# Sixteen gathers in a row, or in fours between weight splits: a new fill plan for a two-layer hybrid decoder step

**Profiler page.** How to read it: one execution, slowest core, us unless ns; L and a number is a source line. 1 busy time by engine, 2 the same in 40 slices (tenths; PEclk the granted TensorE clock), 3 DMA queues, 4 the chain that set the end, 5 groups by cost and what they waited for, 6 DMA issues and landing times.

```text
span 3193.2 us, 55835 instructions
## 1 busy us (share of the span) xinstructions
PE 2778.3 (87%) x21122; PEld 2654.9 (83%) x21122; DVE 1350.7 (42%) x2542; ACT 947.2 (30%) x1732; POOL 1286.7 (40%) x1077
## 2 busy tenths in 40 slices
PE   8899788789958779999998997887997776998997
PEld 7899687768957779899998997777797776998997
DVE  3269365403243443243413884553134334431434
ACT  4222222212222243233422223221223223322432
POOL 5345233644422423244453552237444223332442
PEclk9999799899978889999999998888998778899998
DMA  5323322552611433233343333126434115232332
GB/s 188 109 88 115 131 76 64 168 172 89 205 45 51 141 105 86 84 96 92 90 132 96 106 118 124 60 66 200 154 106 168 53 53 179 63 98 87 90 92 96
DMA packets 180787, 346.33 MB, mean 108 GB/s; under 512 B 21040, under 2 KB 38208, under 8 KB 176240
## 3 DMA queue, kind: packets, MB, share of 16 engines
q1 hardware_dynamic: 174320, 318.46, 32.3%
q0 software_dynamic: 6272, 25.17, 2.4%
HBM read 294.42 MB, written 49.14 MB: 108 GB/s over the span
## 4 chain that ended last, share of the span: by engine, by line
PE 71%; DVE 11%; DMA 5%; ACT 4%; issue 3%; SPq 2%; DVEq 2%; POOL 1%; ACTq 0%; POOLq 0%
PE gp L1084 57%; PE gp L1446 2%; DVE xl L1494 1%; PE pC L1374 1%; PE pC L1292 1%; DMA tA<-tmp_usr 1%; DMA raw<-in_w_in 1%; PE pC L1396 1%; POOL wl L668 1%; PE pD L1165 1%; PE pD L1167 1%; PE pA L1170 1%; DVE on L1525 1%; DVEq L2027 1%; PE pC L1342 1%
## 5 line engine op out<-in xcount | busy, mean ns | idle before, releaser
L668 POOL TENSOR_TENSOR wl<-raw,wh 128x512 fp32r<-128x512 f32 x752 | 1026.8, 1371 | 1661.9 <-ACT wh L751 1635.5
L1084 PE MATMUL gp<-xh,wh 128*128 128x260 f32 x6016 | 1266.8, 293 | 110.3 <-POOL wl L668 73.4
L1084 PE MATMUL gp<-xl,wh 128*128 128x260 f32 x6016 | 1242.3, 289 | 0.0
L1084 PE MATMUL gp<-xh,wl 128*128 128x260 f32 x6016 | 1240.2, 289 | 0.0
L1084 PEld LDWEIGHTS gp<-xh,wh 128*128 128x128 f32 x6016 | 965.9, 196 | 123.0 <-issue 79.6
L1084 PEld LDWEIGHTS gp<-xl,wh 128*128 128x128 f32 x6016 | 960.9, 195 | 0.0
L1084 PEld LDWEIGHTS gp<-xh,wl 128*128 128x128 f32 x6016 | 958.3, 195 | 0.0
L751 ACT ACTIVATE wh<-raw 128x512 fp32r<-128x512 f32 x752 | 471.1, 631 | 1311.0 <-PE gp L1084 1223.3
L676 POOL TENSOR_TENSOR ub<-ub,rr 128x520 f32<-128x520 f32 x124 | 165.2, 1332 | 0.0
L757 ACT ACTIVATE ub<-gp 128x520 f32<-128x520 f32 x124 | 74.4, 600 | 228.9 <-PE gp L1084 228.9
L2109 DVE TENSOR_TENSOR ub<-ub,sl 128x520 f32<-128x520 f32 x32 | 32.7, 1021 | 216.1 <-ACT ub L1043 216.1
(11 more groups left out here) (412 smaller groups left out, 2578.1 us busy)
## 6 DMA issues: line engine op xcount, KB each, us to landing
raw<-in_w_in SPq DMA_DIRECT2D x496, 256.0 KB, 3.2
raw<-in_w_out SPq DMA_DIRECT2D x128, 256.0 KB, 3.0
raw<-in_w_gate SPq DMA_DIRECT2D x128, 256.0 KB, 3.0
out_u<-ub SPq DMA_DIRECT2D x124, 260.0 KB, 3.4
sl<-out_u SPq DMA_DIRECT2D x28, 1040.0 KB, 10.7
sl<-tmp_usr SPq DMA_DIRECT2D x24, 256.0 KB, 7.7
h<-in_x SPq DMA_DIRECT2D x4, 1040.0 KB, 9.0
tmp_mix<-sl SPq DMA_DIRECT2D x4, 1040.0 KB, 5.1
```

The lines of the kernel that those rows point to most:

```text
L668: pool.tensor_tensor(wl[s][:, :, :], raw[s][:, :, :], wh[s][:, :, :].bitcast(F32), ALU.subtract)\
L1084: last = pe.matmul(gp[q][:, j, 0:HALF], w[s][:, k, :], x[:, k0 + k, j, :], start=(start and k == 0 and w is wh and x is xh), stop=(stop an ...
```

**Old kernel.**

- median of 3 runs: 3201.72 us (3194.23 to 3208.66)
- profiled execution: 3195.07 us, span 3193.2 us
- TensorE matmul busy: 2778.3 us, 87% of the span
- GpSimd busy: 1286.7 us, 40%
- VectorE busy: 1350.7 us, 42%
- TensorE's waits for GpSimd's `wl`: 73.4 us in 12 waits, longest 12.5 us
- TensorE's waits at L1196 (first matmuls of an mLSTM chunk) for ScalarE: 71.9 us in 8 waits, longest 24.9 us

**Reference program.**

```python
def mixer_layer(h, ...):
    c = split_cols(rmsnorm(h, g_norm) @ w_in)
    a_o = attend(q, k, v, iq, ik, iw)        # sparse attention, top-k keys
    r_o, ret_s = retention(...)              # chunks of 128, recurrent
    m_o, m_c, m_n, m_m = mlstm(...)          # chunks of 128, recurrent
    g_o, gla_s = gla(...)                    # chunks of 128, recurrent
    mixed = concat(a_out * silu(a_z), r_out * silu(r_z), m_out * silu(m_z), g_out * silu(g_z))
    h = h + mixed @ w_out
    h = h + sigmoid(h @ ple_gw) * (pl @ ple_w)

def dsa_sample(q, k, v, qi, ki, wi):         # per sample
    idx, valid = indexer_select(qi, wi, ki_all, qpos, topk)      # 256 of 2049
    ksel = cache_k[layer, page, off]         # 256 rows of 512 floats per sample
    vsel = cache_v[layer, page, off]
    return sparse_softmax(q, ksel, vsel, valid)
```

**Modification.** GpSimd's gathers go out in fours with splits between them, seven points of the plan that only GpSimd uses; after the value gathers' last four comes none. The points of the other engines move with the numbers of the plan.

```diff
-PLAN += [("As.rows", 12), ("As.lt", 2), ("As.pt", 10), ("R.load", 12)]
+PLAN += [(f"As.r{_n}", _w) for _n, _w in enumerate((2, 2, 2, 1, 2, 3, 3))]
+PLAN += [("As.rows", 1), ("As.lt", 2), ("As.pt", 2), ("R.load", 12)]
...
-PLAN += [("Rs.state", 10), ("Rs.normed", 0), ("M.tiles", 0), ("M.load", 6), ("M.kq", 4)]
+PLAN += [("Rs.state", 10), ("Rs.normed", 0), ("M.tiles", 0), ("M.load", 6), ("M.kq", 11)]
...
                 for n in range(16):
                     gather(keys_gathered[n // 4], L, gathered(n), ins["cache_k"], rowi[:, n % 2 * B + n // 2:n % 2 * B + n // 2 + 1])
-                cuts.upto("As.rows")
+                    if n % 4 == 3:
+                        cuts.upto(f"As.r{n // 4}")
                 for n in range(16):
                     if n % 4 == 0:
                         pool.wait_ge(dve_done, dve_at.at(L, f"As.k{n // 4}"))
                     gather(values_gathered[n // 4], L, gathered(n), ins["cache_v"], rowi[:, n % 2 * B + n // 2:n % 2 * B + n // 2 + 1])
+                    if n % 4 == 3 and n < 15:
+                        cuts.upto(f"As.r{4 + n // 4}")
```

**Predicted.** Around the sample attention TensorE was taken as the bound, idle only where GpSimd owes low parts. Per layer 11 us off, 15 on, 9 off make 5 off, 10 us for both layers: 3190 us, range 3155 to 3222.

**Effect.** New time over old: 0.996, so close to no change.

The kernel takes 3185.6 us after the change and 3199.85 us before it, medians that were measured side by side. The ratio is 0.996, with a 95% interval from 0.9949 to 0.9972, so the change saves 9 to 16 us of 3200.

The account below looks back on a forecast made before the run.

Parts of the forecast that it names:

- The gathers: Sample attention: with gathers in fours and splits between, TensorE waits less for GpSimd, 11 us off per layer.
- the long gaps break into short ones: Sample attention: four long TensorE gaps, two per layer (9.5 us keys, 8.5 us values), become gaps of 2 to 4 us.
- a lower clock behind the short gaps: Sample attention: short gaps also lower TensorE's granted clock; the 11 us per layer is what remains after this, no separate size.
- Four quarters moved from this stretch to ahead of the load: From sample attention to ahead of the mLSTM's load: cancels on TensorE's path, 11.6 us off and 11.6 us on.
- Seven quarters into the mLSTM's load: mLSTM's load: seven quarters last 21 us, their last cut holds the exponentials; first chunk starts about 15 us later per layer.
- Seven quarters out of the sample update: mLSTM's sample update: without the fill, the stores behind it start when VectorE is done, about 9 us earlier per layer.
- The other side named in the forecast: Split gathers wait for weights behind query broadcasts, gaps hardly shrink, load's 15 us stay: about 3218 us; slower had 0.23.

**Why the prediction was close, and which terms were off.**

The forecast was 3190 us, and the kernel takes 3185.6 us. It was right that the change helps and that the help is small. Its chances were worse than its sum: the largest, 0.43, went to a gain of more than half a per cent, while its own sum of 10 us and the measured 14 us are both less than that (16 us); the outcome had 0.34. The small result is a difference of two large effects.

The main cause: **alternating the gathers with the splits saves 31 us, and the seven quarters moved into the mLSTM's load give back 13 to 17 us of it.** With the alternation, and as many quarters in the sample attention and in the load as before, the kernel took 3168.3 us against 3199.2 us (24 to 37 us less by the interval); four of its 24 quarters stood earlier within the sample attention, which may account for a wait of 2.4 us per layer. With the seven quarters moved and nothing else, it took 3216.1 us. With the whole change but those seven quarters left where they were, it took 3171.2 us.

- **The gathers (predicted: 11 us off per layer).** The step that the long gaps break into short ones held. From the key penalty's matmul, just ahead of the gathers, to the sample output's matmuls, TensorE's waits for GpSimd fell from 18.1 and 16.8 us in the two layers, two waits in each, to 8.4 and 10.8 us in five each, the longest 5.6 us where 4 us were forecast. With equal numbers of quarters they fell to 10.8 and 8.4 us, also in five each. The term was a little small: with equal numbers of quarters the stretch became 12.6 and 14.7 us shorter. One step of it went the other way: the forecast subtracted for a lower clock behind the short gaps, but in the first layer the mean granted clock of the stretch went up, from 0.88 to 0.96, and TensorE needed 3.1 us less for the same 582 matmuls.
- **Four quarters moved from this stretch to ahead of the load (predicted: cancels).** It cancels as far as these runs resolve: with these four moved or not, the kernel took 3171.2 or 3168.3 us, intervals overlapping.
- **Seven quarters into the mLSTM's load (predicted: 15 us on per layer).** This is why the idle time of TensorE there (23.8 us before the change) was not free to use. ScalarE cuts the quarters' high parts in its program behind the SiLU, and the SiLU waits for VectorE's convolution. So TensorE still stood for 15.7 us, then ran the seven quarters in 22.9 us, and ScalarE, busy with their cuts until 910.5 us, could start the first chunk's exponentials only then. From SiLU to first chunk it went from 13.0 to 30.6 us. The term was too small by 2.7 us, most of it because the block takes 22.9 us and not 21, at a granted clock of 0.88. The rest lies ahead of the block and behind it, where ScalarE has a table load of 1.28 us which used to lie in its idle time. That the order on ScalarE is the cause was tried: with four of its eleven cuts put ahead of the SiLU, and the same eleven quarters, the part from SiLU to first chunk fell from 30.6 to 18.1 us and the kernel took 3171.1 us.
- **Seven quarters out of the sample update (predicted: 9 us off per layer).** 10.3 and 9.8 us off. The seven quarters are 20 us of TensorE's work, but no more than this can be won, as without them VectorE's sums set the end. In the first layer 8.6 us of it is the time in which SyncE's loads of the next weights waited for the fill, with the store behind them: so long the store was issued behind VectorE's last sum before, and at once after. Another 1.6 us is VectorE's, whose sums ended 42.9 us behind the start of the sample update instead of 44.6 us.

From the key penalty to the SiLU the changed kernel is 12.7 and 14.7 us shorter in the two layers, from SiLU to first chunk 17.7 and 18.0 us longer, and in the sample update 10.3 and 9.8 us shorter: 5.3 and 6.5 us off, 11.8 us in all, where the medians differ by 9 to 16 us. This checks the terms and not the total: the two profiled executions differ by only 5.4 us, since the stretches outside these parts, which the change leaves as they were, were 6 us longer in the one after, and runs of one kernel lie up to 20 us apart. That the forecast's 5 us per layer came so near is in part luck: its three errors (2 to 4 us too little off, 3 us too little on, 1 us too little off) partly cancel.

The other side named in the forecast, gaps that hardly shrink and 3218 us, did not come. Its figure does not follow from its terms either: without the 11 us off, 15 us on and 9 us off per layer make 3212 us. The gaps did shrink to about half, though the weights of the next quarters queued behind the query broadcasts as feared: the chain of waits of the changed kernel shows one such load of 9.14 us at 588.8 us.

**What to carry to other kernels.**

Where one engine both issues gathers and feeds the critical engine, let it alternate, in groups shorter than the work that lies ready for the critical engine; here groups of four (5 us) against four ready quarters (11.6 us). No other group size was tried. Before filling an idle stretch, look at when the helpers of the fill come free in their own program order: fill that becomes ready only at the end of the stretch is added to the path instead of hidden. And split a change of several parts into its parts by the stages of the trace, since two large effects can look like one small one.

**What the runs showed of the hardware that was not expected.**

- With four of ScalarE's cuts ahead of the SiLU, GpSimd's splits ran beside VectorE's convolution. There VectorE's operations of 0.22 us took up to 1.26 us and those of 0.74 us up to 1.84 us. The convolution took 17.8 us instead of 12.7 us, which took back about 5 of the 12.5 us that the earlier cuts had won per layer.
- With five short gaps TensorE's clock was higher than with two long ones. With the same 24 quarters, the granted clock of the sample attention's stretch was 0.96 and 0.94 in the two layers with 10.8 and 8.4 us of waits in five pieces, and 0.88 and 0.86 with 18.1 and 16.8 us in two. Whether the number of gaps or their total makes the difference, no run separates.
